# TensorE branches on the extra blocks ahead of expert 30 instead of between the last two down products

**Trace summary.** One profiled execution on the slowest core, in us unless ns is written; L12 is line 12 of the kernel. 1 busy time (PEld: TensorE's weight loads), 2 busy tenths in 40 slices (PEclk: granted clock), 3 DMA queues, 4 the chain that ended last, 5 costly groups with the idle time before them and its releaser, 6 DMA issues.

```text
span 1121.8 us, 13253 instructions
## 1 busy us (share of the span) xinstructions
PE 1056.5 (94%) x5416; PEld 480.9 (43%) x5416; DVE 365.1 (33%) x623; ACT 211.1 (19%) x322; POOL 21.7 (2%) x34
## 2 busy tenths in 40 slices
PE   7999999999997999999999999999999999999987
PEld 6998973333332333233333333333333332333336
DVE  5548756333220212123321233222222222222326
ACT  5346613111110101011110111111101110111126
POOL 1230000000000000000000000000000000000000
PEclk9999999999998999999999999999999999999989
DMA  8675789999999999999999999999999999999970
GB/s 322 232 302 182 296 367 407 428 428 429 432 429 431 434 433 432 410 410 431 430 430 430 429 431 433 436 433 432 431 430 430 427 426 428 427 428 429 424 290 38
DMA packets 29359, 441.16 MB, mean 393 GB/s; under 512 B 3472, under 2 KB 5392, under 8 KB 7312
## 3 DMA queue, kind: packets, MB, share of 16 engines
q1 hardware_dynamic: 28752, 438.99, 92.7%
q10 hardware_dynamic: 576, 1.72, 0.4%
HBM read 438.08 MB, written 2.62 MB: 393 GB/s over the span
## 4 chain that ended last, share of the span: by engine, by line
PE 52%; DMA 43%; DVE 2%; ACT 1%; issue 1%; SPq 0%; ACTq 0%; DVEq 0%
PE ps L725 50%; DMA ring<-in_w_down 38%; DMA ring<-in_w_gate_up 4%; PE ps L984 1%; DMA ring<-in_w_o_pool 1%; DVE ring_split L1149 1%; DMA ring<-in_x_t 1%; PE ps L939 1%; ACT ring_split L490 1%; PE ps L946 0%; DVE sel L1143 0%; PE ps L861 0%; PE ps L820 0%; DVE ring L1162 0%; DVE ring L1186 0%
## 5 line engine op out<-in xcount | busy, mean ns | idle before, releaser
L725 PE MATMUL ps<-ring,xg 128*64 128x512 f32 x2048 | 449.6, 594 | 17.6 <-DMA ring<-in_w_gate_up 17.5
L725 PEld LDWEIGHTS ps<-ring,xg 128*64 128x64 f32 x2048 | 143.0, 137 | 320.3 <-issue 286.4
L725 PE MATMUL ps<-ring,mid 128*64 128x512 f32 x1024 | 238.6, 618 | 26.4 <-DMA ring<-in_w_down 22.6
L1350 DVE TENSOR_TENSOR xg<-ps,consts 128x512 f32<-128x512 f32 x32 | 22.1, 692 | 638.9 <-PE ps L939 638.9
L725 PEld LDWEIGHTS ps<-ring,mid 128*64 128x64 f32 x1024 | 72.9, 141 | 170.9 <-issue 139.5
L597 ACT ACTIVATE gu_sb<-ps 128x1024 f32<-128x1024 f32 x32 | 32.7, 1023 | 463.2 <-PE ps L725 463.2
L1379 DVE TENSOR_TENSOR acc<-acc,ps 128x1024 f32<-128x1024 f32 x62 | 72.7, 1214 | 0.0
L725 PE MATMUL ps<-acc_split,ring_split 128*128 128x256 f32 x384 | 70.3, 284 | 2.0 <-DVE ring L1162 2.0
L1149 DVE TENSOR_TENSOR ring_split<-ring,ring_split 128x2048 fp32r<-128x2048 f32 x22 | 51.0, 2329 | 32.5 <-ACT ring_split L490 32.5
L725 PEld LDWEIGHTS ps<-acc_split,ring_split 128*128 128x128 f32 x384 | 60.2, 192 | 2.5 <-DVE ring L1162 2.4
L725 PE MATMUL ps<-hfn,pick 128*64 128x512 f32 x256 | 60.6, 593 | 0.0
(11 more groups left out here) (171 smaller groups left out, 629.4 us busy)
## 6 DMA issues: line engine op xcount, KB each, us to landing
ring<-in_w_gate_up SPq DMA_DIRECT2D x40, 4096.0 KB, 27.1
ring<-in_w_gate_up SPq DMA_DIRECT2D x40, 2048.0 KB, 30.2
ring<-in_w_down SPq DMA_DIRECT2D x20, 4096.0 KB, 21.1
ring<-in_w_down SPq DMA_DIRECT2D x20, 2048.0 KB, 23.7
ring<-in_w_gate_up SPq DMA_DIRECT2D x16, 1024.0 KB, 9.3
ring<-in_w_in SPq DMA_DIRECT2D x15, 1024.0 KB, 5.4
ring<-in_w_down SPq DMA_DIRECT2D x8, 1024.0 KB, 27.9
ring<-in_w_out SPq DMA_DIRECT2D x4, 1024.0 KB, 4.7
```

Source lines behind the costliest of these rows:

```text
L725: return pe.matmul(o, l, r, start=start, stop=stop, **kw)
L1350: tt(xg[:, h, :, :].rearrange("p (a c) s -> p a c s", a=2), bank(6).rearrange("p (c a s) -> p a c s", c=4, a=2), consts[:, C_FFN:C_FFN + K ...
```

**Timings so far.**

- time, median of 3 runs (lowest to highest): 1121.83 us (1120.02 to 1122.35)
- the profiled execution: its own time, its span: 1123.59 us, 1121.8 us
- mean granted TensorE clock: 0.988
- busy: TensorE, VectorE, ScalarE: 94%, 33%, 19% of the span
- read from HBM: 438.08 MB, 393 GB/s over the span
- chain that ended last: TensorE, DMA, VectorE, ScalarE: 52%, 43%, 2%, 1%
- mean of the matmuls of gate and up (x2048), of down (x1024): 594 ns, 618 ns

**Reference program.**

```python
def moe_ffn(hf, router_w, router_b, w_gate_up, b_gate_up, w_down, b_down):
    logits = (hf @ router_w + router_b).astype(jnp.float32)
    top_vals, top_idx = lax.top_k(logits, TOP_K)
    ...
    def run_block(args):
        tok, wt, e = args
        xb = hf[tok]
        gu = xb @ w_gate_up[e] + b_gate_up[e]
        glu_in = jnp.minimum(gu[:, 0::2], SWIGLU_LIMIT)
        lin = jnp.clip(gu[:, 1::2], -SWIGLU_LIMIT, SWIGLU_LIMIT)
        hid = (lin + 1) * (glu_in * jax.nn.sigmoid(SWIGLU_ALPHA * glu_in))
        y = hid @ w_down[e] + b_down[e]
        return y * wt[:, None]
...
        x = x + moe_ffn(hf, ...).reshape(b, s, d)
        hp = rms_norm(x, norm_ple_g[i])
        x = x + jax.nn.sigmoid(hp @ w_ple_gate[i]) * (p[i] @ w_ple_proj[i])
    return rms_norm(x, norm_final_g)
```

**Modification.** Expert 30's step, expert 31's products, the scatters behind them and the whole gate product are put into a function, `last_part`, which is written out twice. TensorE waits for the lists, reads the count behind expert 29's step and takes one of the two copies; the copy for a count over 0 has the loop over the extra blocks behind expert 31's down product. The order of TensorE's work within a copy is that of before. The other engines' code is the same.

```diff
--- before.py
+++ after.py
@@ -1051,36 +1051,8 @@
                 with pe.Fori(first, last) as it:
                     for h in range(2):
                         pe_step(2 * it + h, h, gu_counts(it, 0, whole), dn_counts(2 * it + h - 1, 0, whole))
-            for e in range(26, E - 1):
+            for e in range(26, E - 2):
                 pe_step(e, e % 2, gu_counts(e // 2, 10), dn_counts(e - 1, 20), proj=e == PROJ_STEP)
-            gate_up(E - 1, 1, gu_counts(15, 10))
-            turn_sel(E - 2, E - 1)
-            turn_gu(E - 1)
-            turn_sel(E - 1, 0, 5)
-            down(E - 2, 0, 16, 0, s_dn_late)
-
-            pe.wait_ge(lists_ready, 1)
-            n_extra = pe.value_load(lists[0:1, 2 * N_EXTRA:2 * N_EXTRA + 1], min_val=0, max_val=N_EXTRA)
-            with pe.If(n_extra > 0):
-                down(E - 1, 0, 16, 4, s_dn_last, 0)
-                pe.wait_ge(sel_ready, E)
-                pe.wait_ge(y_ready, E)
-                with pe.Fori(0, n_extra) as i:
-                    n = i + E
-                    gather(n, 1, n - 1)
-                    turn_sel(n, n - 1)
-                    turn_gathered(n)
-                    gate_up(n, 1, gu_counts(i + 16, 10))
-                    turn_gu(n)
-                    down(n, n - 1, i * 16 + 16, 4, s_dn_extra)
-                    scatter(n, n - 1, n + 1)
-                    pe.wait_ge(added, 2 * n)
-            with pe.If(n_extra < 1):
-                down(E - 1, 0, 16, 4, s_dn_last, 0)
-            pe.wait_ge(sel_ready, E)
-            pe.wait_ge(y_ready, E - 1)
-            pe.wait_ge(added, 2 * (E - 1))
-
 
             def last_scatter(i, b):
                 for half in range(2):
@@ -1088,12 +1060,6 @@
                     last = mm(bank(4 + 2 * b + half), sel_end[i][s, b * P:(b + 1) * P], y_end[i][s, :], i == 0, i == 1)
                     if i:
                         last.then_inc(last_scat, 1)
-            last_scatter(0, 0)
-            pe.wait_ge(y_ready, E)
-            last_scatter(1, 0)
-            last_scatter(0, 1)
-            last_scatter(1, 1)
-
             def turn_x2(b):
                 for half in range(2):
                     pe.wait_ge(x2_ready, 2 * b + half + 1)
@@ -1110,22 +1076,61 @@
                 if ks[-1] == KD - 1:
                     last.then_inc(gate_done, 1)
 
-            turn_x2(0)
-            for k in range(4):
-                gate(0, k)
-                gate(1, k)
-            turn_x2(1)
-            for k in (4, 5):
-                gate(0, k)
-                gate(1, k)
-            for k in (0, 1):
-                gate(2, k)
-                gate(3, k)
-                gate(4, k)
-            gate(0, 6, 7)
-            gate(1, 6, 7)
-            for piece in (2, 3, 4):
-                gate(piece, *range(2, KD))
+
+
+            def last_part(extra=None):
+                pe_step(E - 2, 0, gu_counts(15, 10), dn_counts(E - 3, 20))
+                gate_up(E - 1, 1, gu_counts(15, 10))
+                turn_sel(E - 2, E - 1)
+                turn_gu(E - 1)
+                turn_sel(E - 1, 0, 5)
+                down(E - 2, 0, 16, 0, s_dn_late)
+                down(E - 1, 0, 16, 4, s_dn_last, 0)
+                if extra is not None:
+                    pe.wait_ge(sel_ready, E)
+                    pe.wait_ge(y_ready, E)
+                    with pe.Fori(0, extra) as i:
+                        n = i + E
+                        gather(n, 1, n - 1)
+                        turn_sel(n, n - 1)
+                        turn_gathered(n)
+                        gate_up(n, 1, gu_counts(i + 16, 10))
+                        turn_gu(n)
+                        down(n, n - 1, i * 16 + 16, 4, s_dn_extra)
+                        scatter(n, n - 1, n + 1)
+                        pe.wait_ge(added, 2 * n)
+                pe.wait_ge(sel_ready, E)
+                pe.wait_ge(y_ready, E - 1)
+                pe.wait_ge(added, 2 * (E - 1))
+
+                last_scatter(0, 0)
+                pe.wait_ge(y_ready, E)
+                last_scatter(1, 0)
+                last_scatter(0, 1)
+                last_scatter(1, 1)
+
+                turn_x2(0)
+                for k in range(4):
+                    gate(0, k)
+                    gate(1, k)
+                turn_x2(1)
+                for k in (4, 5):
+                    gate(0, k)
+                    gate(1, k)
+                for k in (0, 1):
+                    gate(2, k)
+                    gate(3, k)
+                    gate(4, k)
+                gate(0, 6, 7)
+                gate(1, 6, 7)
+                for piece in (2, 3, 4):
+                    gate(piece, *range(2, KD))
+            pe.wait_ge(lists_ready, 1)
+            n_extra = pe.value_load(lists[0:1, 2 * N_EXTRA:2 * N_EXTRA + 1], min_val=0, max_val=N_EXTRA)
+            with pe.If(n_extra < 1):
+                last_part()
+            with pe.If(n_extra > 0):
+                last_part(n_extra)
 
         @block.vector
         def _(dve):
```

**Outcome.** Run time stayed within half a per cent, down by 0.34%.

The changed kernel takes 1117.31 us (median of 16 runs, 1114.8 to 1119.85) against 1120.62 us (16 runs, 1120.02 to 1122.35) before: the ratio is 0.9966, 95% interval 0.9958 to 0.9974, so 2.9 to 4.7 us are gone.

What follows compares the result with a forecast made beforehand. Weights' transfers set the pace through the experts, with TensorE nearly as full; from expert 31's down product on, TensorE and the engines it feeds. 1121.8 - 5.6 + 1.0 = 1117.2 us, 8 times in 10 between 1115.0 and 1120.5.

Steps and rivals of the forecast that it cites:

- What comes off the end: Between the two last down products: of TensorE's 3.75 us idle, 2.90 us can be saved; 0.85 us of waiting for VectorE remains.
- The clock stays full with so short a pause: Last down product: with a pause of 0.85 us, full clock instead of 0.72, 7.30 us instead of 10.00, saving 2.70 us.
- Both terms together: At the last down product: the saved pause and the full clock behind it, 5.6 us off the end.
- The same pause is added ahead of expert 30: Pause of 3.75 us, of which weight waits take up 3.17; 0.6 us stays, or 3.3 at a lower clock; 1 us taken.
- side case: Ahead of expert 30: fewer taken jumps without extra blocks may make the pause shorter, and then nothing of it stays.
- the case with a lower clock: Ahead of expert 30: the clock falls behind the added pause too, 2.7 us more, so 3.3 us stays.
- The strongest way to the other side: Clock falls for expert 30's gate-and-up and the last down product: 6.0 us added, 2.9 saved, 1124.9 us; slower given 0.06.
- The sum: Whole kernel: 1121.8 - 5.6 + 1.0 = 1117.2 us.
- the added 1 us: Ahead of expert 30: what stays of the added pause, taken between the cases of nothing, 0.6 and 3.3 us.

**Why the prediction was right in the total and wrong in one step.**

The main cause of the gain is that TensorE no longer makes a long taken jump (a branch behind which it goes on at another place than the next instruction) while work still waits for it: before, it jumped over the code for extra blocks to the second branch and stood idle for 3.75 us, and the matmuls behind the pause ran at a lower clock. In the changed kernel the code for no extra block comes first and is entered without a jump; the jump over the other copy stands behind TensorE's last matmul, where nothing waits for it. With the count of extra blocks read at its old place, between the last two down products, but with the code for no extra block entered without a jump, the kernel took 1117.03 us, as the changed kernel does (1117.31 us), against 1121.04 us before. With the count read at the new place, ahead of expert 30, but with a jump over the copy for extra blocks, it took 1120.77 us, which is the time before. So what makes the gain is that the code for no extra block is entered without a jump, and not the place where the count is read.

*What comes off the end: 2.90 us of the pause, as VectorE's activations have to be waited for anyway.* Right. What stayed of the pause is 0.89 us, ended by VectorE; the last down product begins 2.85 us earlier, counted from the end of expert 29's step (55.15 us behind it instead of 58.00 us). The rest is not VectorE's lack of time: in a second trace of the changed kernel VectorE stood idle for 4.61 us ahead of its last step, until expert 30's down product had read the one buffer of activations (`hid` in the kernel, `mid` in the profile), and then wrote it in 0.69 us. What a second buffer would give was not run.

*The clock stays full with so short a pause: another 2.70 us.* Right. The granted clock was 1.00 throughout the last down product in the changed kernel, 0.50 behind the pause in a second trace of the kernel before (the lower of its two levels, 1.2 of 2.4 GHz), and the product took 7.3 us where it had taken 10.0 and 9.6 us. In the first trace of the changed kernel 0.47 us went to a new wait for the last weights, within this product. Both terms together, less this wait, are 5.1 us up to the scatters (67.93 - 62.86 us behind expert 29's step), and that is what the rest of the two traces keeps: 105.15 - 100.1 us.

*The same pause is added ahead of expert 30, and 0 to 3.3 us of it stays; 1 us was put into the sum.* This step failed. Nothing was added: the gate and up product of expert 30 follows expert 29's scatters without idle time, and TensorE's four waits for weights in experts 30 and 31 are 3.19 us against 3.17 us. The pause was laid to the register read and the branches as such; that the new order of the two branches leaves no taken jump ahead of expert 30, which the prediction had only as a side case, was the whole matter. Where a jump was put there by swapping the branches, the pause was 6.36 us instead of the 3.75 us that the prediction moved, the lower clock cost 1.3 us instead of 2.7, and 3.6 us were left of both, where the case with a lower clock had 3.3. What was misjudged is thus that there is a jump at all; the two sizes missed on opposite sides.

*The strongest way to the other side: a pause and a lower clock at both places.* It did not come, as there is no pause ahead of expert 30 and only 0.89 us ahead of the last down product, with the granted clock at 1.00.

*The sum: 4.6 us less, 1117.2 us.* The median came out at 1117.31 us, 3.3 us below the median of before; the interval of the ratio makes it 2.9 to 4.7 us less. The traces give more: the stretch behind expert 29's step is 105.15 and 104.8 us in the two traces before, and 99.6 to 100.1 us in the four traces without the pause. Why the medians show somewhat less than these 5 us was not settled. Part of it may be chance: the changed kernel taken again lay 3.85 us below the kernel before by the medians, the kernel with the old place and no jump ahead of the last down product 4.01 us, and the one with the short jump added 4.83 us, and the intervals of all three reach beyond 5 us. Expert 29's step ends up to 4.6 us apart between traces, at 1012.97 to 1017.56 us, so a single pair of spans says little here. That the total came within 0.1 us is luck: the sum began at 1121.8 us, the span of one trace, which lies 1.2 us above the median of before over 16 runs (1120.62 us), and its gain of 4.6 us was 1.3 us more than the medians show. Within the gain, the added 1 us, which was wrong, stood in for a difference whose cause is open.

What stops TensorE at the long jump was narrowed down, not shown in every part. A taken jump over two waits at the old place left the pause at 0.89 us and the time at 1117.63 us. In each of the three traces with a pause, packets of instructions are fetched inside it (one of 16 KB in each pause of 3.7 us, two in the pause of 6.36 us), and none lies in the 5 us around the short jump. A packet alone makes no pause: such packets also come while TensorE runs on, as at 991.1 and 1018.5 us in the kernel before and at 1071.75 us, within the last down product, in the changed kernel. The Trainium skill, page "Runtime: NRT & Kernel Launch", section "Instruction fetch mechanics", says that a taken branch to code outside the part already loaded has to wait for a DMA transfer of that code. The traces agree in the packets and in the short jump. That the fetch is what TensorE waits for is the likeliest reading and not shown: from the start of the last packet in a pause to the first matmul behind it 2.8 to 3.9 us pass, of which the packet itself takes 1.0 to 2.2 us, and no run here takes the rest apart.

**What to carry to other kernels.**

Where an engine decides between two long pieces of code, the likely one should follow its branch without a jump, and the rare one should be jumped to; the price of the other order was paid here in idle time that the profile puts down to "issue" (2.9 us that could be saved), and again in the clock behind it (2.7 us). The jump past the rare code does not vanish with that: it has to stand where nothing waits for the engine, as here behind its last matmul, and for that the work that follows must be written out inside the branch. Before a wait is moved to where it may hide, it is worth finding what it consists of: here the count read at its old place, with the likely branch first and all of TensorE's remaining work inside it, made the whole gain. A bare swap of the two branches at the old place, with the scatters left behind both, was not run; it would have put the jump ahead of these scatters. And a pause laid on an engine that waits now and then for weights is taken up by these waits only as far as they reach, here a little over 3 us out of a pause of 6.36 us.

**What the hardware showed that was not expected.**

The two long jumps cost differently: the pause was 3.75 and 3.68 us at the jump over a down product and one loop body, with one packet of instructions fetched, and 6.36 us at the jump over a whole copy of the last part, in the kernel with the branches swapped, with two. Loops jump back without any such pause: from 230 to 1000 us the view of waits of the kernel before has no wait of TensorE for "issue", and between 370 and 900 us, through most of the ten rounds of a loop over two experts, no packet of instructions is fetched at all. The Trainium skill, page "Advanced Engine Details and Errata", section "Control Flow Timing", puts a branch itself at about 51 ns and one with a comparison at about 108 ns. That agrees with the short jump, which vanishes within 0.89 us: what is dear here is not the branch as such but a long way to jump, most likely because the code there is not loaded yet.
